# Two of the four weight sums of a seven-product feed-forward made by accumulating DMAs

**Trace summary.** The page is one execution under the profiler, slowest core; times in us unless marked ns, Lnnn a source line. Parts: engine busy times, 40 slices in busy tenths (PEclk is TensorE's granted clock), DMA queues, the critical chain, the costliest instruction groups (busy, mean ns, idle before and its releaser), DMA issues.

```text
span 2702.7 us, 51426 instructions
## 1 busy us (share of the span) xinstructions
PE 2501.3 (93%) x20664; PEld 2350.8 (87%) x20664; DVE 1667.7 (62%) x2601; ACT 1417.6 (52%) x1946; POOL 912.5 (34%) x759
## 2 busy tenths in 40 slices
PE   7989999999999889889899799999999998889886
PEld 7967898998999889889789579999999998889886
DVE  4343677776412787787743536777763147887886
ACT  3252676776532455455442527677765326564453
POOL 4312111111112446556553031111111124556554
PEclk9999999999999999999899999999999999999998
DMA  4225467767776245545422255767777752555553
GB/s 147 79 114 203 114 194 200 180 184 190 168 166 148 87 96 140 121 118 141 106 87 79 105 213 152 194 173 189 187 179 180 170 140 58 122 133 135 118 127 84
DMA packets 121288, 386.43 MB, mean 143 GB/s; under 512 B 12784, under 2 KB 12848, under 8 KB 114656
## 3 DMA queue, kind: packets, MB, share of 16 engines
q0 software_dynamic: 52928, 200.44, 32.7%
q1 hardware_dynamic: 68128, 182.74, 21.0%
HBM read 354.06 MB, written 29.07 MB: 142 GB/s over the span
## 4 chain that ended last, share of the span: by engine, by line
PE 56%; DVE 17%; DMA 9%; ACT 5%; issue 5%; DVEq 4%; POOL 1%; ACTq 1%; POOLq 1%; SPq 0%
PE acc L539 11%; PE acc L540 11%; PE acc L542 11%; PE acc L657 4%; PE acc L660 3%; PE acc L659 3%; DMA wring_parts<-in_wst 3%; DMA out_stout<-region 2%; DVE region_parts L1710 2%; DMA big<-in_wst 2%; DVE region L2041 2%; DVEq L1645 1%; DVE region L2153 1%; DVE region L2159 1%; DVE xlo_parts L1710 1%
## 5 line engine op out<-in xcount | busy, mean ns | idle before, releaser
L539 PE MATMUL acc<-xhi,whi 128*128 128x272 f32 x2592 | 728.2, 299 | 8.9 <-DMA wring_parts<-in_wst 6.5
L540 PE MATMUL acc<-xlo_parts,whi 128*128 128x272 f32 x2592 | 699.8, 289 | 0.0
L542 PE MATMUL acc<-xhi,wring_parts 128*128 128x272 f32 x2592 | 537.8, 289 | 0.0
L539 PEld LDWEIGHTS acc<-xhi,whi 128*128 128x128 f32 x2592 | 488.8, 189 | 32.6 <-issue 29.6
L540 PEld LDWEIGHTS acc<-xlo_parts,whi 128*128 128x128 f32 x2592 | 488.9, 189 | 2.7
L1130 ACT ACTIVATE whi<-wring 128x1024 fp32r<-128x1024 f32 x216 | 227.4, 1053 | 356.1 <-DMA wring<-in_wst 326.2
L542 PEld LDWEIGHTS acc<-xhi,wring_parts 128*128 128x128 f32 x2592 | 406.0, 188 | 0.0
L2294 POOL DMA_DIRECT2D wring_parts<-in_wst x142 | 124.2, 907 | 644.4 <-ACT wring_parts L1133 562.9
L2315 POOL TENSOR_TENSOR big_parts<-big,big_parts 128x512 fp32r<-128x512 f32 (+1 forms) x128 | 212.8, 1685 | 200.3 <-DVE big L1656 200.3
L2287 POOL TENSOR_TENSOR wring_parts<-wring,whi 128x1024 fp32r<-128x1024 f32 x74 | 180.8, 2449 | 257.6 <-ACT whi L1130 247.8
L2315 POOL TENSOR_TENSOR wring_parts<-wring,whi 128x512 fp32r<-128x512 f32 x120 | 198.6, 1677 | 127.9 <-DVE wring L1656 107.4
(11 more groups left out here) (335 smaller groups left out, 6250.3 us busy)
## 6 DMA issues: line engine op xcount, KB each, us to landing
wring<-in_wst SPq DMA_DIRECT2D x246, 512.0 KB, 3.9
wring_parts<-in_wst POOLq DMA_DIRECT2D x172, 512.0 KB, 6.9
region<-scratch_ac POOLq DMA_DIRECT2D x16, 1088.0 KB, 8.7
region<-in_st POOLq DMA_DIRECT2D x16, 1024.0 KB, 6.2
out_stout<-region POOLq DMA_DIRECT2D x16, 1024.0 KB, 7.7
big<-in_wst SPq DMA_DIRECT2D x64, 256.0 KB, 5.2
big<-in_wst SPq DMA_DIRECT2D x32, 512.0 KB, 3.9
big_parts<-in_wst POOLq DMA_DIRECT2D x32, 512.0 KB, 7.2
```

The lines of the kernel that those rows point to most:

```text
L539: nc.tensor.matmul(o, w_hi_, hi, start=first, stop=False)
L540: nc.tensor.matmul(o, w_hi_, lo, start=False, stop=False)
L542: mm = nc.tensor.matmul(out[:, 512 * h:512 * h + HT], w_lo_, parts(h)[0], start=False, stop=last)
```

**Old kernel.**

| what | value |
|---|---|
| time, median of 3 runs | 2698.37 us (2697.74 to 2701.76) |
| profiled execution: its own time, its span | 2704.61 us, 2702.7 us |
| PE matmul busy | 2501.3 us (93%) |
| DVE busy | 1667.7 us (62%) |
| ACT busy | 1417.6 us (52%) |
| POOL busy | 912.5 us (34%) |
| HBM traffic | 142 GB/s over the span |

**Reference program.**

```python
hid = jnp.square(jax.nn.relu(jnp.einsum('bld,df->blf', x, w_up)))      # 1024 -> 4096
x = layer_norm(DEEPNORM_ALPHA * x + jnp.einsum('blf,fd->bld', hid, w_down), ln2_g, ln2_b)
```

**Patch.** The sums A11+A21 and A21+A22 are no longer made on DVE. SP loads A21 twice, into blocks 1 and 5; then POOL, in a new function `quad_summing(n)` placed right ahead of `quad_low(n)`, waits for these loads and issues two DMAs that add A22 to block 1 and A11 to block 5 from DRAM. DVE makes the other two sums (`sum_two`, `sum_four`), the first of them after both accumulating DMAs have landed; their places among the work of DVE's slots move, and the turns and their remainders (`turns`, `turns_low`) go ahead of them. ACT rounds the turns ahead of blocks 1 to 6 of the next quad in every kind of slot. In `quad_low`, the accumulating DMA of the remainders is issued one block earlier, and POOL starts after the first of DVE's sums instead of the last. DVE writes one corner twice (`b12` in SBUF, `c12` in PSUM).

```diff
@@ load_quad (SP)
-                if piece == 0:
-                    out, src = out[:, 0, :], src[:, 0:512]
-                elif piece == 1:
-                    out, src = out[:, 2, :], src[:, 512:1024]
...
+                else:
+                    sp.dma_start(out[:, 1, :], src[:, 0:512]).then_inc(q_loaded21[n % 2], 16)
...
+                    sp.dma_start(out[:, 5, :], src[:, 0:512]).then_inc(q_loaded21[n % 2], 16)
@@ order of the loads of quad n, each after the product of quad n-2
-                    for at, piece in sorted(((done[1], 0), (max(done[4], done[5]), 2), (done[2], 1))):
+                    for at, piece in sorted(((done[1], "A11"), (max(done[5], done[7]), "A21"), (done[4], "A22"),
+                                             (done[2], "A12"))):
@@ quad_high (ACT)
                 elif lo == 1:
-                    act.wait_ge(q_loaded12[n % 2], 16 * use + 16)
-                    act.wait_ge(q_summed, 2 * g + 1)
+                    act.wait_ge(q_summing[n % 2], 32 * use + 32)
@@ sums (DVE)
-            def sums_one(L, n):
+            def sum_two(L, n):
...
-                dve.wait_ge(q_loaded[n % 2], 32 * use + 32)
+                dve.wait_ge(q_loaded[n % 2], 48 * use + 48)
+                dve.wait_ge(q_summing[n % 2], 32 * use + 32)
...
-                nc.vector.tensor_tensor(raw_[:, 5, :], raw_[:, 0, :], raw_[:, 1, :], ALU.add)
-                nc.vector.tensor_tensor(raw_[:, 1, :], raw_[:, 1, :], raw_[:, 3, :], ALU.add)
-                dve.drain().then_inc(q_summed, 1)
...
+                nc.vector.tensor_tensor(raw_[:, 4, :], raw_[:, 0, :], raw_[:, 1, :], ALU.add).then_inc(q_summed, 1)
@@ up_slot (DVE)
-                sums_one(L, n + 1)
-                sums_two(L, n + 1)
+                    turns(L, prev)
                 row_one(L, n)
-                sums_three(L, n + 1)
-                if prev is not None:
-                    turns(L, prev)
-                row_two(L, n)
                 if prev is not None:
                     hidden_low(L, prev)
+                    turns_low(L, prev)
+                sum_two(L, n + 1)
+                row_two(L, n)
+                sum_four(L, n + 1)
                 corner22(L, n)
                 corner21(L, n)
-                if prev is not None:
-                    turns_low(L, prev)
@@ down_slot (DVE)
-                if n + 1 < QUADS:
-                    sums_one(L, n + 1)
-                    sums_two(L, n + 1)
                 down_six(L, n, q, p)
...
                 down_one(L, n, q, p)
+                if n + 1 < QUADS:
+                    sum_two(L, n + 1)
                 down_five(L, n, p)
+                if n + 1 < QUADS:
+                    sum_four(L, n + 1)
@@ POOL
+            def quad_summing(L, n):
+                use = L * len(range(n % 2, QUADS, 2)) + n // 2
+                at = L * STORED + UNITS + 2 * n
+                pool.wait_ge(q_loaded21[n % 2], 32 * use + 32)
+                for block, u, lo in ((1, at + 1, 512), (5, at, 0)):
+                    pool.dma_start(q_raw[n % 2][:, block, :], row(A["wst"], u, "u p n -> (u p) n")[:, lo:lo + 512],
+                                   accum_op=ALU.add).then_inc(q_summing[n % 2], 16)
@@ quad_low (POOL)
-                pool.wait_ge(q_summed, 2 * g + 2)
+                pool.wait_ge(q_summed, 2 * g + 1)
                 pool.wait_ge(q_high, 4 * g + 1)
                 tensor(0, 1)
                 pool.wait_ge(q_high, 4 * g + 2)
                 tensor(1, 2)
-                pool.wait_ge(q_high, 4 * g + 3)
-                tensor(4, 5)
                 pool.wait_ge(q_high, 4 * g + 4)
...
                     "u p n -> p u n")[:, :, 512:1024].bitcast(F32R), accum_op=ALU.add).then_inc(q_added[n % 2], 16)
+                pool.wait_ge(q_high, 4 * g + 3)
+                tensor(4, 5)
                 tensor(5, 7)
@@ POOL's order
                 for n in range(1, QUADS):
+                    quad_summing(L, n)
                     quad_low(L, n)
```

More of the change, by code:

```diff
@@ L371, in build @@
         y_turned = X[2].rearrange("p (e j q n) -> p e j q n", e=2, j=2, q=4)
+        c12 = X[3][:, 0:HT]
         bank = {"Z": acc[0][:, 0:HT], "X": acc[0][:, 512:512 + HT], "Y": acc[1][:, 0:HT], "W": acc[1][:, 512:512 + HT]}
@@ L419, in build @@
         wab_ld, gate_th, mrg_done = sem("wab_ld"), sem("gate_th"), sem("mrg_done")
-        q_loaded, q_loaded12 = ([sem(f"{n}{b}") for b in range(2)] for n in ("q_loaded", "q_loaded12"))
+        q_loaded, q_loaded21, q_summing = ([sem(f"{n}{b}") for b in range(2)]
+                                           for n in ("q_loaded", "q_loaded21", "q_summing"))
         q_summed, q_high, q_low, q_done = (sem(n) for n in ("q_summed", "q_high", "q_low", "q_done"))
@@ L472, in load_quad @@
             def load_quad(L, n, piece):
-                unit_at = L * STORED + UNITS + 2 * n + (piece == 2)
+                unit_at = L * STORED + UNITS + 2 * n + (piece in ("A21", "A22"))
                 src = A["wst"][bass.ds(unit_at, 1)].rearrange("u p n -> (u p) n")
                 out = q_raw[n % 2]
-                if piece == 0:
-                    out, src = out[:, 0, :], src[:, 0:512]
-                elif piece == 1:
-                    out, src = out[:, 2, :], src[:, 512:1024]
-                else:
-                    out, src = out[:, 1:4:2, :], src.rearrange("p (b n) -> p b n", b=2)
-                sp.dma_start(out, src).then_inc((q_loaded12 if piece == 1 else q_loaded)[n % 2], 16)
+                if piece == "A11":
+                    sp.dma_start(out[:, 0, :], src[:, 0:512]).then_inc(q_loaded[n % 2], 16)
+                elif piece == "A12":
+                    sp.dma_start(out[:, 2, :], src[:, 512:1024]).then_inc(q_loaded[n % 2], 16)
+                elif piece == "A22":
+                    sp.dma_start(out[:, 3, :], src[:, 512:1024]).then_inc(q_loaded[n % 2], 16)
+                else:
+                    sp.dma_start(out[:, 1, :], src[:, 0:512]).then_inc(q_loaded21[n % 2], 16)
+                    if n == 1:
+                        slot, use = unit(L, U_FFN)
+                        sp.wait_ge(w_used[slot], use + 2)
+                    sp.dma_start(out[:, 5, :], src[:, 0:512]).then_inc(q_loaded21[n % 2], 16)
             for L in range(DEPTH):
@@ L492, in _ @@
                     load(L, u)
-                for piece in (0, 2, 1):
+                for piece in ("A21", "A11", "A22", "A12"):
                     load_quad(L, 0, piece)
@@ L499, in _ @@
                     sp.wait_ge(w_used[slot], use + 2)
-                for piece in (0, 2, 1):
+                for piece in ("A11", "A22", "A12", "A21"):
                     load_quad(L, 1, piece)
@@ L1196, in quad_high @@
                 if lo == 0:
-                    act.wait_ge(q_loaded[n % 2], 32 * use + 32)
+                    act.wait_ge(q_loaded[n % 2], 48 * use + 48)
                 elif lo == 1:
-                    act.wait_ge(q_loaded12[n % 2], 16 * use + 16)
-                    act.wait_ge(q_summed, 2 * g + 1)
+                    act.wait_ge(q_summing[n % 2], 32 * use + 32)
                 else:
@@ L1271, in quad_slot @@
                     quad_high(L, n + 1, 0, 1)
-                if kind == "first":
+                if prev is not None:
                     turns_high(L, prev)
@@ L1277, in quad_slot @@
                     quad_negated(L, n + 1)
-                if kind != "first" and prev is not None:
-                    turns_high(L, prev)
                 if kind in ("up", "head"):
@@ L1511, in _ @@
                         quad_high(L, 0, 1, 4)
-                    elif m == ROUGH + 1:
+                    elif m == ROUGH + 2:
                         quad_high(L, 0, 4, 7)
@@ L1642, in sums_one, with sum_four @@
                         unit_done(unit(L, U_FFN + k))
-                nc.vector.tensor_tensor(raw_[:, 5, :], raw_[:, 0, :], raw_[:, 1, :], ALU.add)
-                nc.vector.tensor_tensor(raw_[:, 1, :], raw_[:, 1, :], raw_[:, 3, :], ALU.add)
-                dve.drain().then_inc(q_summed, 1)
-            def sums_two(L, n):
+                nc.vector.tensor_tensor(raw_[:, 4, :], raw_[:, 0, :], raw_[:, 1, :], ALU.add).then_inc(q_summed, 1)
+            def sum_four(L, n):
                 raw_ = q_raw[n % 2]
[L1649 to L1653, removed]
                 dve.drain()
-                dve.wait_ge(q_loaded12[n % 2], 16 * use + 16)
                 nc.vector.tensor_tensor(raw_[:, 6, :], raw_[:, 2, :], raw_[:, 4, :], ALU.add).then_inc(q_summed, 1)
             def sums(L, n):
-                sums_one(L, n)
-                sums_two(L, n)
-                sums_three(L, n)
+                sum_two(L, n)
+                sum_four(L, n)
             def x_turns(L):
@@ L1685, in corner12 @@
                 dve.wait_ge(q_done, product_done(L, n, 3))
-                nc.vector.tensor_tensor(b12, u2, bank["Y"], ALU.add).then_inc(q_dve, 1)
+                nc.vector.tensor_tensor(b12, u2, bank["Y"], ALU.add)
```

(21 more changed lines are left out.)

**Predicted.** A serial POOL loop was taken to bound each quad: 8.1 + 4.0 + 0.75 + 1.3 + 2.8, 17 us (15.6 with quicker landings) against 12.5. Taking 4.2 us lost over 62 quads, 260 us, gave 2960 us, range 2860 to 3050.

**After the run.** The kernel now needs 11.1% more time.

| what | before | after |
|---|---|---|
| time | 2699.74 us (median of 4) | 3001.6 us (median of 4) |
| ratio after to before | | 1.1108, 95% interval 1.1073 to 1.1143 |
| PE matmul busy | 2501.3 us (93%) | 2594.7 us (87%) |
| DVE busy | 1667.7 us (62%) | 1519.2 us (51%) |
| POOL busy | 912.5 us (34%) | 1046.3 us (35%) |

One of the four executions after took 4837.87 us; it is left out of the ratio, and the other three took 2993.36 to 3006.76 us, the middle one 2996.43 us. The loss is 299 us (0.1108 times 2699.74). DVE lost 148 us of busy time, and of the engines only POOL has a larger share than before (35% instead of 34%); the time went into waiting.

The account below looks back on a forecast made before the run.

Parts of the forecast that it names:

- POOL waits for its own transfer once per quad: On POOL, next quad's two adding DMAs follow this quad's remainders and gate the next ones: 3.1 to 4.5 us lost per quad.
- The length of the loop: POOL's serial round from one quad's remainders to the next: 17 us, or 15.6 with quicker landings, against 12.5 before.
- from the first issue to DVE's sum: Two adding DMA issues on POOL, the second 0.75 us later, landing about 7.4 us after that: 8.1 us.
- the remainder DMA with the last three blocks: End of the loop on POOL: 0.75 us for the DMA of the remainders, then blocks of 1.3 and 2.8 us.
- the stretch between landing and the remainder DMA: ACT rounds twice at 1.5 us and negates in 1.06, together 4.0, beside 3.3 us for DVE's sum and POOL's remainders.
- What a landing costs: Adding DMAs in POOL's loop: about 7.4 us, as the 512 KB one; about 6 us estimated for two half-sized ones.
- the lower bound: Two half-sized adding DMAs landing in about 6 us, an estimate, which makes the loop 15.6 us.
- The relief of DVE: Two sums of about 0.7 us leave DVE per quad, worth at most 1.5 us in slots DVE bounds.
- The strongest way to the other side: Adding transfers keep the loop under 12.5 us; DVE's relief saves about 1 us in some 32 slots: 2665 us; faster 0.04.
- Traffic: Loading A21 twice and rereading A11 and A22 lengthens DMA landings further; no size given.

**Why the prediction was right.**

- **Main cause: POOL waits for its own transfer once per quad.** The prediction said that the two adding DMAs of the next quad are issued only behind the remainders of this quad, that the next remainders need what they bring, and that this closes a loop. That holds. Without the adding DMAs the kernel took 2742.58 us, so they cost about 260 of the 299 us. With adding DMAs of half the size in the same place (for 27 of 31 quads) that nobody waits for it took 2753.43 us, while with a quarter of the size and the wait it took 2846.72 us in a single execution: it is the wait, not the traffic. Full-sized DMAs without the wait were not measured. The predicted 2960 us (2860 to 3050) stood against 3001.6 us.
- **The length of the loop** was predicted at 17 us, or 15.6 us with quicker landings; it measures 17.60 us in the period from 2657.50 to 2675.10 us, and 17.2 and 17.4 us on average in the two layers. That is 4.7 us more than the 12.7 us of before; the prediction had taken 4.2 us. Over the 58 periods from quad 1 to quad 30 in both layers this is 270 us. Two terms were a little too long: from the first issue to DVE's sum 8.1 us were predicted and 7.67 us passed (2666.65 to 2674.32 us), and for the remainder DMA with the last three blocks 4.85 us were predicted and 4.31 us passed (2662.34 to 2666.65 us). That they offset part of the next term, which was too short, and that the total came so close to 17, is partly luck.
- **The mis-sized term is the stretch between landing and the remainder DMA:** 4.0 us were predicted (two ACT roundings of 1.49 us and a negation of 1.06 us), and 5.70 us passed (2674.32 to 2680.02 us). The way that ends last does not run along ACT alone. ACT's second rounding needs DVE's last sum, which comes after the first sum (0.69 us) and a drain (0.35 us), and which took 1.43 us, not 0.69. During just that sum POOL was subtracting. The Trainium skill, page "SBUF — State Buffer", section "SBUF: two separate sides", says that a DVE operation with two inputs in SBUF and a GpSimd operation that reads SBUF exclude each other on a shared port; the trace agrees, 0.69 us without and 1.43 us beside POOL's remainders. In 8 of the 62 quads this sum began 0.04 us ahead of a block of POOL's instead of in the middle of one: there it took 0.69 us, and POOL's block took 1.8 us instead of 1.3.
- **What a landing costs:** the prediction took the 7.4 us of a single 512 KB adding DMA as the price of the second of two half-sized ones, 0.75 us after the first, and gave about 6 us as the other bound, which no row of before shows. The second DMA, for which the loop waits, was issued 0.58 us after the first and landed 7.0 us later in the quad shown, and 6.6 us later by the median of all 62 quads; the first landed in 4.6 us. So the term lay between the two bounds. With the lower bound alone the loop, 15.6 us, would have come out 1.7 us short, as much as the stretch behind the landing took more than predicted.
- **The relief of DVE** was put at up to 1.5 us in the slots that DVE bounds. In all it did not show: without the adding DMAs the kernel was 1.4% slower than before, not faster. In its trace the eight slots in which a group of second-layer products begins take 16.1 us on average instead of 18.8 us (22 us less in all), but the other fifty take 12.2 us instead of 11.7 (29 us more), and some 25 us more pass at the starts of the two feed-forwards. How much of either is due to the two sums and how much to the moved order was not tested.
- **Left out of the sum** was the moved work at the start of each feed-forward. In the changed kernel 46.2 and 47.4 us pass from the first remainder DMA of a feed-forward to the second, instead of 33.3 and 33.9 us, thus 26 us of the loss in both layers. With the sums of the first two quads put back, on top of removing the adding DMAs, the kernel gained some 17 us (ratio 1.0076 against 1.0140).
- **The strongest way to the other side,** transfers so quick that the loop stays under 12.5 us, would need still quicker landings than 64 KB transfers give: with these, both landed 4.0 us after the first issue by the median, the quad still took 14.0 us and more.
- **Traffic** was named as lengthening landings further. In the changed kernel neither the plain 256 KB loads (3.1 and 4.0 us against 4.8 and 5.0 before) nor the 512 KB adding DMAs (6.1 and 7.5 us against 7.4 and 7.8) show a lengthening. Where one adding DMA is issued right behind another it does lengthen: with the two issued 0.74 us behind the 512 KB one they took 8.1 us instead of 5.4 to 5.6 by the median, and of the 3.5 us taken out of the loop only 1.5 us were gained (15.9 instead of 17.3 us per quad on average; the kernel took 2911.88 us).

The granted TensorE clock fell from 0.976 to 0.944 over the span. PE is not in the loop, and in 100 us stretches of the feed-forwards it was busy 70 to 78% of the time. What the lower clock cost by itself was not separated, but it is a small part: matmuls are 4% of the chain of waits there (2440 to 2960 us), some 20 us per feed-forward.

**What to carry to other kernels.**

Before moving work to a DMA, follow the program order of the engine that issues it: if that engine's next instruction needs what the DMA brings, its latency, and not its cost of issue, is added to every round, even if the engine is a third busy. A transfer is cheap when it is waited for a round later; that needs buffers that are free early enough, which no run here tried. The Trainium skill, page "DMA: Bandwidth & Descriptors", section "Rules for kernel authors", gives the rule: issue early, compute, wait late. Here two 128 KB transfers per quad that were waited for only a quad later cost 6 to 11 us, and two 64 KB ones that were waited for at once 104 us. Moving the issue forward by a few instructions is worth less than these instructions last, if it lands behind another transfer of the same engine: here 1.5 of 3.5 us per quad.

**What the runs showed of the hardware.**

- Of two adding DMAs issued 0.58 us apart, the first landed 3.2 us after its issue at 64 KB each, 3.6 us at 128 KB and 4.6 us at 256 KB, and the second 3.5, 4.2 and 6.6 us after its own (medians). From 64 to 256 KB each, both bring 384 KB more, and from the first issue to the second landing 3.2 us more pass (4.0 and 7.2 us). The Trainium skill, page "DMA: Bandwidth & Descriptors", section "Anatomy of one DMA — SWDGE (gpsimd) path", gives 2.0 us plus bytes at 436 GB/s; by it, as an estimate, a single one of 256 KB would take 2.6 us. The measured adding ones took 1.8 times (the first) and 2.5 times (the second) as long; no plain DMA of this size from POOL was measured beside them.
- The same two 256 KB DMAs took a median of 7.9 us over both when issued 0.74 us behind a 512 KB adding DMA of the same engine, instead of 5.5 us when issued 4.3 us behind it.
- DVE's addition of two 128x512 blocks took 0.69 us while POOL was idle and 1.43 us when it began during POOL's subtraction, on blocks of the same size in the same slot.
